# Attention steps of a two-layer kernel in another order: the sample's softmax between the prompt's two halves, and a norm's rstd taken ahead of three queued weight splits

**Profile.** One profiled execution on the slowest core, in us unless ns is written; L12 is line 12 of the kernel. 1 busy time (PEld: TensorE's weight loads), 2 busy tenths in 40 slices (PEclk: granted clock), 3 DMA queues, 4 the chain that ended last, 5 costly groups with the idle time before them and its releaser, 6 DMA issues.

```text
span 490.7 us, 13496 instructions; the slowest of 8 cores (485.4 to 490.7 us)
## 1 busy us (share of the span) xinstructions
PE 438.1 (89%) x4795; PEld 369.7 (75%) x4795; DVE 371.1 (76%) x636; ACT 294.4 (60%) x520; POOL 101.1 (21%) x168
## 2 busy tenths in 40 slices
PE   0999999997998999999999999999875889678696
PEld 0789544477875799999999999995444778578596
DVE  2864928348677556899999988788678686999877
ACT  3834251126344258777877766677557496888763
POOL 1010000020000001455555450000100002868500
PEclk9999999998999999999999999999885598998879
DMA  7997603915302226899999969999815686999994
GB/s 197 319 308 239 181 1 88 297 44 144 116 1 85 76 98 174 231 286 304 293 281 286 295 183 290 295 287 323 299 43 172 201 239 168 278 307 320 294 278 152
DMA packets 29801, 103.94 MB, mean 212 GB/s; under 512 B 4453, under 2 KB 4869, under 8 KB 29480
## 3 DMA queue, kind: packets, MB, share of 16 engines
q1 hardware_dynamic: 29240, 101.26, 68.3%
q0 software_dynamic: 496, 1.83, 1.0%
HBM read 101.19 MB, written 2.13 MB: 211 GB/s over the span
## 4 chain that ended last, share of the span: by engine, by line
PE 76%; issue 7%; DVE 6%; DMA 5%; ACT 5%; SPq 1%; DVEq 0%; ACTq 0%; POOL 0%; POOLq 0%
PE PS L320 51%; PE PS L412 9%; DMA stage<-in_w 3%; DMA xT<-in_x 3%; PE PS L637 3%; DVE wL L988 2%; PE PS L497 2%; ACT wH L737 2%; PE PS L406 2%; PE PS L499 1%; PE PS L365 1%; PE PS L458 1%; PE PS L687 1%; PE PS L698 1%; PE PS L487 1%
## 5 line engine op out<-in xcount | busy, mean ns | idle before, releaser
L988 DVE SCALAR_TENSOR_TENSOR wL<-stage,wH 128x1024 f16<-128x1024 f32 x184 | 221.2, 1223 | 27.9 <-ACT wH L737 17.1
L737 ACT ACTIVATE wH<-stage 128x1024 f16<-128x1024 f32 x184 | 188.9, 1045 | 58.8 <-DMA stage<-in_w 25.9
L320 PE MATMUL PS<-zH,wH 128*128 128x206 f16 (+1 forms) x704 | 133.8, 231 | 12.9 <-issue 8.3
L320 PE MATMUL PS<-zH,wL 128*128 128x206 f16 (+1 forms) x704 | 133.1, 231 | 0.0
L320 PE MATMUL PS<-zL,wH 128*128 128x206 f16 (+1 forms) x704 | 133.1, 230 | 0.0
L320 PEld LDWEIGHTS PS<-zH,wH 128*128 128x128 f16 x704 | 71.5, 102 | 14.9 <-issue 14.5
L320 PEld LDWEIGHTS PS<-zL,wH 128*128 128x128 f16 x704 | 71.8, 102 | 0.6
L320 PEld LDWEIGHTS PS<-zH,wL 128*128 128x128 f16 x704 | 71.2, 101 | 0.0
L320 PE MATMUL PS<-hH,wH 128*128 128x206 f16 (+1 forms) x352 | 66.1, 230 | 4.9 <-POOL hL L1473 3.0
L320 PE MATMUL PS<-hH,wL 128*128 128x206 f16 (+1 forms) x352 | 65.8, 229 | 1.4 <-issue 1.4
L320 PE MATMUL PS<-hL,wH 128*128 128x206 f16 (+1 forms) x352 | 65.7, 229 | 0.0
(11 more groups left out here) (288 smaller groups left out, 726.8 us busy)
## 6 DMA issues: line engine op xcount, KB each, us to landing
stage<-in_w SPq DMA_DIRECT2D x184, 512.0 KB, 6.3
xT<-in_x SPq DMA_DIRECT2D x3, 522.0 KB, 11.6
C<-in_cols SPq DMA_DIRECT2D x1, 1082.5 KB, 14.9
out_mem<-Cnew POOLq DMA_DIRECT2D x1, 1028.0 KB, 4.3
xT<-in_x SPq DMA_DIRECT2D x2, 261.0 KB, 7.7
C<-in_mem SPq DMA_DIRECT2D x1, 514.0 KB, 20.0
out_y<-xT SPq DMA_DIRECT2D x8, 37.0 KB, 3.3
gwS<-in_gw SPq DMA_DIRECT2D x1, 256.0 KB, 13.2
```

Source lines behind the costliest of these rows:

```text
L320: m = nc.tensor.matmul(o, unit(a, n)[:, 128 * j:128 * (j + 1)], x, start=first and k == ks[0] and i == 0, stop=last and k == ks[-1] and i ...
L737: nc.scalar.activation(unit(0, n), stage[:, n % STAGE, :], ACT.Copy, scale=WSCALE).then_inc(hi_ready, 1)
L988: stt(out=unit(1, n), in0=stage[:, n % STAGE, :], scalar=WSCALE, in1=unit(0, n), op0=ALU.mult, op1=ALU.subtract).then_inc(lo_ready, 1)
```

**Timings so far.**

| | before |
|---|---|
| runs, us | 547.9, 493.74, 494.75 (median 494.75) |
| the profiled execution, us | 492.5 |
| its span on the slowest core (core 2), us | 490.7 |
| spans of the 8 cores, us | 485.4 to 490.7 |
| busy on core 2, share of the span | PE 89%, DVE 76%, ACT 60%, POOL 21% |
| DMA over the span | 103.94 MB, mean 212 GB/s |
| chain that ended last | PE 76%, issue 7%, DVE 6%, DMA 5%, ACT 5% |

**Computes.**

```python
def swa_qkv(h, pos, w_qkv, q_norm, k_norm):
    proj = h @ w_qkv
    ...
    q = rope_partial(rmsnorm(q, q_norm).astype(jnp.float32), pos).astype(h.dtype)
    k = rope_partial(rmsnorm(k, k_norm).astype(jnp.float32), pos).astype(h.dtype)
    return q, k, v

def swa_attend(q, k, v, mask, sinks):
    ...
    s = jnp.einsum('...qkgd,...skd->...kgqs', qg, k, preferred_element_type=jnp.float32) * (SWA_HEAD_DIM ** -0.5)
    s = jnp.where(mask[..., None, None, :, :], s, -jnp.inf)
    sink = sinks.astype(jnp.float32).reshape(SWA_KV_HEADS, SWA_GROUP, 1, 1)
    m = jnp.maximum(s.max(-1, keepdims=True), sink)
    p = jnp.exp(s - m)
    denom = p.sum(-1, keepdims=True) + jnp.exp(sink - m)
    o = jnp.einsum('...kgqs,...skd->...qkgd', (p / denom).astype(v.dtype), v)
    return o.reshape(q.shape)

def reference(...):
    ...
        else:
            yp, k1, v1 = swa_prompt(hp, w_swa_qkv[j], swa_q_norm[j], swa_k_norm[j], swa_sinks[j], w_swa_out[j])
            ys, k2, v2 = swa_sample(hs, cache_swa_k[j], cache_swa_v[j], w_swa_qkv[j], swa_q_norm[j],
                                    swa_k_norm[j], swa_sinks[j], w_swa_out[j])
        xp = xp + yp
        xs = xs + ys
        hp = rmsnorm(xp, norm_ffn[i])
        hs = rmsnorm(xs, norm_ffn[i])
        fp, c1 = conv_glu(hp, zconv, w_ffn_up[i], ffn_conv_w[i], ffn_conv_b[i], w_ffn_down[i])
```

**Change tried.** ACT splits three units fewer before it takes the rstd of the attention's norm, one more right behind it, and DVE takes the other two after the keys are done. The keys are turned two units of queries earlier, and the first half's queries are turned and read by ACT before the last unit of queries. The scores come in the order first half, sample, second half, and the softmax on DVE and ACT in the same order. The probabilities of the sample are turned after those of the first half, and its mix stands before the second half's. The output projection's first two tiles take their first four feature blocks before the second half's low part is there. The calls `splits` are spread anew over the steps of ACT and DVE.

```diff
@@ -242,7 +242,7 @@
...
             "ac_tr", "ac_in", "k_in", "v_in", "ksq", "qsq", "krs", "qrs", "krss", "qrss",
-            "kn", "qn", "ktr", "ktr_in", "qtr", "qtr_in", "sc", "sc_half", "mx", "sk", "ex", "pn", "pt", "pt_in",
+            "kn", "qn", "ktr", "ktr_in", "qtr", "qtr_in", "sc", "scs", "sc_half", "pns", "pts", "pts_in", "mx", "sk", "ex", "pn", "pt", "pt_in",
             "pt_in2", "av",
...
@@ -624,6 +624,21 @@
             pe.wait_ge(fm_free, RES0["sout"])
+            def queries_turned(j):
+                pe.wait_ge(s["qn"], j + 1)
+                if j == 0:
+                    pe.wait_ge(s["masks"], 1)
+                    pe.wait_ge(s["ktr_in"], 2)
+                for g in range(GQ):
+                    m = nc.tensor.transpose(PS[:, 6 + j, N1 * g:N1 * (g + 1)],
+                                            qtok[:, 512 * j + 128 * g:512 * j + 128 * (g + 1)], ident[0:N1, 0:N1])
+                m.then_inc(s["qtr"], 1)
+                for b in range(3):
+                    nc.tensor.matmul(PS[0:QR, 3 * j + b, 0:2 * NP], ident16[0:QR, 0:QR],
+                                     mask16[0:QR, 2 * NP * b:2 * NP * (b + 1)], start=True, stop=False,
+                                     skip_group_check=True)
...
@@ -638,23 +653,13 @@
...
                     m.then_inc(unit_used, 1)
+                    if c == 1 and u == 0:
+                        keys_turned()
                     if c == 1 and u == 2:
-                        keys_turned()
-            pe.wait_ge(s["masks"], 1)
-            pe.wait_ge(dKV, 32)
-            for j in range(2):
-                pe.wait_ge(s["qn"], j + 1)
-                if j == 0:
-                    pe.wait_ge(s["ktr_in"], 2)
-                for g in range(GQ):
-                    m = nc.tensor.transpose(PS[:, 6 + j, N1 * g:N1 * (g + 1)],
-                                            qtok[:, 512 * j + 128 * g:512 * j + 128 * (g + 1)], ident[0:N1, 0:N1])
-                m.then_inc(s["qtr"], 1)
-                for b in range(3):
-                    nc.tensor.matmul(PS[0:QR, 3 * j + b, 0:2 * NP], ident16[0:QR, 0:QR],
-                                     mask16[0:QR, 2 * NP * b:2 * NP * (b + 1)], start=True, stop=False,
-                                     skip_group_check=True)
+                        queries_turned(0)
+            def pair_scores(j):
...
@@ -667,7 +672,12 @@
...
+            pair_scores(0)
+            queries_turned(1)
+            pe.wait_ge(dKV, 32)
             nc.tensor.matmul(PS[:, 6, 0:SK], ident16[:, :], smask16[:, :], start=True, stop=False, skip_group_check=True)
+            pe.wait_ge(s["qtr_in"], 4)
             for kv in range(KVH):
...
@@ -675,7 +685,9 @@
...
                                      start=False, stop=True, skip_group_check=True)
-            m.then_inc(s["sc"], 1)
+            m.then_inc(s["scs"], 1)
+            pair_scores(1)
...
@@ -700,15 +712,15 @@
...
-            for kv in range(3):
-                turn_probs(kv)
+            turn_probs(0)
+            turn_probs(1)
+            pe.wait_ge(s["pns"], 1)
+            nc.tensor.transpose(PS[:, 6, 256:384], PSm[:, 0:WIN], ident)
+            nc.tensor.transpose(PS[0:TB, 6, 384:512], PSm[:, WIN:SK], ident).then_inc(s["pts"], 1)
             mix(0)
+            turn_probs(2)
             turn_probs(3)
-            pe.wait_ge(s["pn"], 5)
-            nc.tensor.transpose(PS[:, 6, 256:384], PSm[:, 0:WIN], ident)
-            nc.tensor.transpose(PS[0:TB, 6, 384:512], PSm[:, WIN:SK], ident).then_inc(s["pt"], 1)
-            mix(1)
-            pe.wait_ge(s["pt_in"], 5)
+            pe.wait_ge(s["pts_in"], 1)
             for kv in range(KVH):
...
@@ -717,8 +729,18 @@
...
             m.then_inc(s["av"], 1)
+            mix(1)
+            def sout_part(m, ks):
+                fm(SEG0["sout"] + m, [ring(TILE0["sout"] + m)[:, 0:N1]], lambda b, k: [(hnH1, hnL1)[b][:, k, :]],
+                   first=ks[0] == 0, last=ks[-1] == KD - 1, ks=ks, blocks=ks)
+            pe.wait_ge(s["ol"], 2)
+            for m in range(2):
+                sout_part(m, range(4))
             pe.wait_ge(s["ol"], 3)
-            square("sout", lambda b, k: [(hnH1, hnL1)[b][:, k, :]], N1)
+            for m in range(KD):
+                sout_part(m, range(4, KD) if m < 2 else range(KD))
             ffn(1, N1, 2)
...
@@ -894,8 +916,9 @@
             act.preload_act_table_set("natural_log_exp_and_others")
-            splits(SEG0["kv"] + 1 + RING + LATE)
+            splits(SEG0["kv"] - 2 + RING + LATE)
             norm_rstd(1)
+            splits(SEG0["kv"] - 1 + RING + LATE)
             act.wait_ge(s["azero"], 1)
...
@@ -912,9 +935,16 @@
...
+            def queries_in(j):
+                act.wait_ge(s["qtr"], j + 1)
+                src = PS[:, 6 + j, 0:GQ * N1].rearrange("p (g t) -> p g t", g=GQ)
+                nc.scalar.activation(qP[:, j], src[:, :, 0:NQ], ACT.Copy).then_inc(s["qtr_in"], 1)
+                nc.scalar.activation(qS[:, j], src[:, :, N1 - TB:N1], ACT.Copy).then_inc(s["qtr_in"], 1)
...
             head_rstd(rsk[:, :, :], eps, s["krs"])
-            splits(SEG0["kv"] + 2 + RING + LATE)
+            splits(SEG0["kv"] + 1 + RING + LATE)
             for c in range(2):
...
@@ -922,53 +952,57 @@
...
                 if c == 0:
-                    splits(SEG0["kv"] + 3 + RING + LATE)
                     act.wait_ge(s["ktr"], 1)
...
                     nc.scalar.activation(vS[:, :], PS[0:TB, 6, 0:KVH * HD], ACT.Copy).then_inc(s["ktr_in"], 1)
+                    splits(SEG0["kv"] + 3 + RING + LATE)
+                    queries_in(0)
             splits(SEG0["aq"] + RING + LATE)
-            for j in range(2):
-                act.wait_ge(s["qtr"], j + 1)
-                src = PS[:, 6 + j, 0:GQ * N1].rearrange("p (g t) -> p g t", g=GQ)
-                nc.scalar.activation(qP[:, j], src[:, :, 0:NQ], ACT.Copy).then_inc(s["qtr_in"], 1)
-                nc.scalar.activation(qS[:, j], src[:, :, N1 - TB:N1], ACT.Copy).then_inc(s["qtr_in"], 1)
-                if j == 0:
-                    splits(SEG0["aq"] + 2 + RING + LATE)
-            for x in range(3):
-                act.wait_ge(s["mx"], x + 1)
+            queries_in(1)
+            for i, x in enumerate((0, 2, 1)):
+                act.wait_ge(s["mx"], i + 1)
                 if x < 2:
...
                                              accum_out=st[0:QR, x, 3, n:n + 1])
-                    act.wait_ge(s["sk"], x + 1)
+                    act.wait_ge(s["sk"], i + 1)
                     nc.scalar.activation(st[0:QR, x, 4, :], st[0:QR, x, 2, :], ACT.Exp).then_inc(s["ex"], 1)
-                    if x == 0:
-                        splits(SEG0["aq"] + 3 + RING + LATE)
                 else:
...
                                          accum_out=st[:, x, 3, 0:1])
-                    act.wait_ge(s["sk"], x + 1)
+                    act.wait_ge(s["sk"], i + 1)
                     nc.scalar.activation(st[:, x, 4, 0:1], st[:, x, 2, 0:1], ACT.Exp).then_inc(s["ex"], 1)
-            for kv in range(KVH):
+                    splits(SEG0["aq"] + 1 + RING + LATE)
+            def probs_high(kv):
...
                 nc.scalar.activation(PT[:, kv, 0, :], PS[:, PT_BANK[kv][0], 0:GQ * NQ], ACT.Copy).then_inc(s["pt_in"], 1)
-                if kv in (1, 2):
-                    splits(SEG0["aq"] + 3 + kv + RING + LATE)
-            act.wait_ge(s["pt"], 5)
-            nc.scalar.activation(PTS[:, 0, :], PS[:, 6, 256:384], ACT.Copy)
-            nc.scalar.activation(PTS[0:TB, 1, :], PS[0:TB, 6, 384:512], ACT.Copy).then_inc(s["pt_in"], 1)
-            for j in range(2):
-                act.wait_ge(s["av"], j + 1)
+            def mixed_high(j):
...
                                      ACT.Copy).then_inc(s["oh"], 1)
-                if j == 0:
-                    splits(SEG0["aq"] + 6 + RING + LATE)
-            act.wait_ge(s["av"], 3)
+            probs_high(0)
+            probs_high(1)
+            act.wait_ge(s["pts"], 1)
+            nc.scalar.activation(PTS[:, 0, :], PS[:, 6, 256:384], ACT.Copy)
+            nc.scalar.activation(PTS[0:TB, 1, :], PS[0:TB, 6, 384:512], ACT.Copy).then_inc(s["pts_in"], 1)
+            splits(SEG0["aq"] + 3 + RING + LATE)
+            probs_high(2)
+            probs_high(3)
+            act.wait_ge(s["av"], 1)
+            mixed_high(0)
+            splits(SEG0["aq"] + 5 + RING + LATE)
+            act.wait_ge(s["av"], 2)
             nc.scalar.activation(hnH1[:, :, N1 - TB:N1], PS[:, 7, 0:64].rearrange("p (g t) -> p g t", t=TB),
                                  ACT.Copy).then_inc(s["oh"], 1)
+            act.wait_ge(s["av"], 3)
+            mixed_high(1)
             splits(SEG0["aq"] + 7 + RING + LATE)
...
@@ -1327,28 +1362,29 @@
...
-            def soft_max(x):
-                dve.wait_ge(s["sc"], x + 1)
+            def soft_max(i, x):
                 t, cols, r = soft_rows(x)
                 if x < 2:
+                    dve.wait_ge(s["sc"], x + 1)
```

(53 more changed lines are left out.)

**After the run.** Faster: a run takes 1.1% less time than it did.

| | before | after |
|---|---|---|
| median of the runs, us | 494.25 (4 runs) | 487.92 (4 runs, 486.58 to 489.65) |
| ratio to the kernel before | 1 | 0.9886, 95% interval 0.986 to 0.9913 |
| profiled execution, its slowest core, us | 492.5, 490.7 | 488.41, 486.9 |
| mean of the eight cores' spans in the profiled execution, us | 487.98 | 483.65 |

What follows compares the result with a forecast made beforehand. It took an engine-to-engine chain between the keys' and output projection's matmuls, with ACT and DVE splits in it, as the bound. About 3 us (rstd) and 1 to 2 (softmax), against about 1, became 4.5, then 4.3 off 494.75: 490.4 us (487.0 to 495.0).

Steps and rivals of the forecast that it cites:

- about 3 us off the path, all of it, and the chain moves with it: Before the queries: PE idles 3.09 us for ACT's rstd; three splits fewer ahead save about 3 us, moving the queries' chain.
- the sum: Whole kernel: projection starting 4.5 us earlier, nearly all of it kept, so 494.75 less 4.3 gives 490.4 us.
- about the same: Softmax on DVE: despite earlier first scores, the work before the second maximum leaves its time about the same.
- about 1 us: Before the queries' end: one turn of queries and masks more, a cost of about 1 us against the gains.
- The last stretch: Before the output projection: sample's mix no longer last, two projection tiles fill the second half's wait; 1 to 2 us gained.
- Nearly all of the gain stands: Behind the projection's start: loads are released by splits that move forward with the attention, so 4.3 us reach the end.
- the 0.2 us that the forecast let go: Behind the projection's start: it was to come 4.5 us earlier, but only 4.3 us were taken off the time.
- The rival: Splits behind attention steps come later, loads stay or slip about two units, full DMA passes it on: about 498 us; no separate chance.

**Why the prediction was right in its time, with two steps mis-sized.**

All points below are means over the eight cores, in us from the end of the keys' matmuls. To turn something is to transpose it on PE. A "split" is the work of ACT and DVE on one unit of weights, a "low part" the f16 low part of the attention's result, and the "first residual" is the first addition of an output projection tile on DVE, with which the second feed-forward network's norm begins.

The forecast was 490.4 us with a range of 487.0 to 495.0 us; measured were 487.92 us at the median. Direction and range held. The gain was under-sized a little: 4.3 us were forecast, 5.6 us (4.3 to 6.9) come out of the ratio.

**The main cause is the rstd of the attention's norm, taken by ACT ahead of three weight splits instead of behind them.** With that part alone the kernel took 0.9933 of the time before (0.9915 to 0.9952), and the mean span of the cores fell by 3.28 us of the 5.28 us that the whole change gives. With everything else of the change and only this part undone, the ratio was 0.9984 (0.9962 to 1.0007). The prediction had "about 3 us off the path, all of it, and the chain moves with it", and this step is right: with only this part changed the rstd was turned 2.79 us earlier, and the first residual came 3.41 us earlier. The postponed splits cost nothing that shows there, because DVE otherwise waits for the queries (on core 2 of the kernel before for 3.41 us).

**A part of the rstd's gain was missing from the sum: the clock.** On four of eight cores the queries behind the wait ran partly at 1.2 GHz: from the turn of the rstd to their end it took 13.45 us in place of 11.77 us. Without the wait it was 11.79 us on all cores, and with only the wait put back into the changed kernel it was 14.22 us on five cores and 12.53 us on three. At the first residual the rstd alone gave 3.41 us: 2.79 us of wait and 0.62 us that are left of this.

**The softmax's order: "about the same" up to the second maximum was right.** From the turn of the rstd, the second maximum and the first probabilities come 0.99 us earlier, but most of that is the clock again: with the rstd's part alone the first probabilities come 0.61 us earlier by this count, and the order adds 0.37 us to the second maximum and 0.38 us to the probabilities. Between the second queries and the probabilities DVE does not rest. Putting the two splits back ahead of the first maximum made that maximum 2.07 us later, and behind it nothing moved but for 0.21 us by which the queries had ended earlier. So what the order gains up to there is the number of splits ahead of the probabilities (five before, three after, at 1.2 us), less the sample's maximum that now stands among them and one turn of queries with masks that is now ahead. For that turn the prediction had about 1 us; the queries ended 1.46 us later with the new order than with the rstd's part alone (13.18 us against 11.72 us).

**The last stretch was mis-sized.** The prediction gave it 1 to 2 us, had all the order's gain come from it, and let the projection start 4.5 us earlier. That is 3 us and 1.5 us; the about 1 us that it set against them is not taken off, and with it the sum would be 3.5 us. From the last probabilities to the projection's first matmul it shrank from 10.72 to 7.22 us, by 3.50 us. The projection started 6.03 us earlier. In this stretch the first half's mix and the turn of the sample's probabilities went ahead of the second half's probabilities, and the sample's mix fills a wait of PE: with the sample's mix put back to the end, PE stood idle for 1.64 us (core 0), the projection's first matmul came 0.92 us later and the first residual 1.15 us later. The other 2.6 us of the 3.50 us are 1.08 us of an early start of two projection tiles (see below) and 1.5 us that no run takes apart. The last probabilities themselves had lost 0.88 us against the rstd's part alone (31.67 us against 30.79 us), so at the first residual the whole order is worth only 0.72 us (with the rstd undone) to 0.81 us (against the rstd alone), about half of the 1.5 us.

**"Nearly all of the gain stands" was wrong at the handover and right behind it.** Of the 6.03 us by which the projection starts earlier only 4.22 us are left at its first residual. The early start of two projection tiles makes 1.08 us of the 6.03 us, and it is no gain at the first residual: with the projection taken whole again, its first matmul came 1.08 us later and the first residual did not move (0.09 us earlier). Over four runs each the mean span was 1.03 us longer with the projection whole, so something at the end is not excluded. The residual hangs on ACT and DVE, which had two splits to do behind the last low part, where before there was one. With one of the two moved into an idle time, the residual came 1.23 us earlier while the last low part came 0.12 us later. In the rows of the changed kernel the order is plain (core 6, PE, then DVE):

```profile
382.05 0.22 PE L320 MATMUL PS<-hnH,wH 128*128 128x76 f16 x1 [0.24 <-issue]
...
382.42 0.43 DVE L1402 TENSOR_TENSOR hnL<-PS,hnH 128x264 f16<-128x264 f32 x1 [0.73 <-ACT hnH L986]
383.37 2.36 DVE L1022 SCALAR_TENSOR_TENSOR wL<-stage,wH 128x1024 f16<-128x1024 f32 x2 [0.51 <-ACT wH L759]
385.64 0.23 DVE L1233 SCALAR_TENSOR_TENSOR xT<-PS,xT 128x76 f32<-128x76 f32 x1
```

The residual starts without idle time when the second split is done. In the kernel before, one split stands there, and the residual waits for PE (core 2):

```profile
387.81 0.22 DVE L1388 TENSOR_TENSOR hnL<-PS,hnH 128x64 f16<-128x64 f32 x1 [1.93 <-ACT hnH L970]
388.78 1.23 DVE L988 SCALAR_TENSOR_TENSOR wL<-stage,wH 128x1024 f16<-128x1024 f32 x1 [0.75 <-ACT wH L737]
390.18 0.24 DVE L1199 SCALAR_TENSOR_TENSOR xT<-PS,xT 128x76 f32<-128x76 f32 x1 [0.17 <-PE PS L320]
```

These two errors, 1.5 us too little at the projection's start and, with the 0.2 us that the forecast let go, 1.6 us too much handed on, nearly cancel. That the sum of 4.3 us is so close to the 4.22 us at the first residual is therefore luck. By cause the 4.22 us are 2.79 us of wait, 0.62 us of clock, which the sum did not have, and 0.81 us of order, where it had about 1.5 us.

**The rival did not come.** It was that splits put behind attention steps come later, the loads slip with them, and the full DMA stretch passes that on, for about 498 us. Instead the last split is 4.14 us earlier and the end 3.87 us. The DMA is as full in the second feed-forward network as before (1.00 at 307 GB/s). What stays open is the difference between the 3.87 us of the two profiled executions and the 5.28 us between the means over all runs (17 of the kernel before, 4 of the changed one). Of it 0.46 us lies ahead of the end of the keys, which came at 341.02 us after and 341.48 us before. No cause for the rest was sought. In the profiles of the two parts less reached the end, too: 1.90 us of the rstd's 3.41 us, and 0.14 us of the order's 0.72 us, where the mean spans over nine and ten runs fell by 3.28 us and 1.18 us.

**What to carry to other kernels.**

A small operation that the next stage's first instruction needs (here two ACT instructions of 0.4 us each) should not stand behind queued bulk work that waits for loads. The work goes into a stretch in which its engine waits anyway, and there it was free here. An earlier start of the matmuls is a gain only if the engine that takes up their first result is free by then: count to the first consumer, not to the first matmul. On an engine without a pause, as DVE here between the second queries and the probabilities, moving work among the steps did nothing, and only taking work from ahead of the step that others wait for did. And where a change lengthens or shortens a wait of PE, look at the granted clock behind it before crediting the new order with the difference.

**What the runs showed of the hardware.**

The granted clock of PE is at one of two levels, 1.00 (2.4 GHz) or 0.50 (1.2 GHz), and values in between are windows with a change inside. Windows of the changed kernel (core 6; PE busy comes first after the length, the clock third from the end):

```profile
358.00:360.70 2.70, 0.00 (x0) 0.00 (x0) 2.32 (x9) 1.49 (x3) 0.00 (x0) 1.00 0.00 0
360.70:362.60 1.90, 1.69 (x25) 1.34 (x25) 1.68 (x4) 0.82 (x4) 0.10 (x1) 0.81 0.00 0
362.60:366.00 3.40, 3.00 (x16) 2.17 (x12) 3.19 (x6) 2.96 (x17) 0.00 (x0) 0.50 0.32 64
366.00:369.80 3.80, 0.00 (x0) 0.00 (x0) 3.38 (x8) 2.31 (x8) 0.00 (x0) 0.50 1.04 337
369.80:382.00 12.20, 11.22 (x58) 7.62 (x58) 10.67 (x19) 7.46 (x20) 0.00 (x0) 0.50 0.50 140
382.00:385.50 3.50, 3.45 (x56) 3.48 (x57) 2.57 (x3) 2.21 (x3) 0.00 (x0) 0.50 0.81 219
385.50:388.00 2.50, 2.50 (x72) 2.50 (x71) 1.29 (x5) 2.03 (x6) 0.00 (x0) 0.95 0.79 229
```

The clock fell only after the idle time of 2.85 us had ended and matmuls ran again. A wait can thus cost more than its length, and not on every core: in the kernel before, after much the same 3.1 us of idle time, core 5 ran on at 2.4 GHz and core 6 went down to 1.2 GHz (for 13.45 us in place of 11.77 us from the turn of the rstd to the end of the queries). What I had not expected is the row of 12.20 us: PE is busy for 92% of it by the trace, with the attention's small f32 matmuls, and stays at 1.2 GHz. It rises only some 3.5 us into the projection's f16 matmuls (1.7 to 3.7 us on the eight cores, and 2.7 to 5.9 us in the kernel before). The Trainium skill, "TensorE: Matmul & The Clock Gate", section "Part 1: The HAM clock gate", has the same two levels and says that the throttled state is the default and that activity releases it. The two levels agree with the rows, and so does the rise in the projection. Why the clock stayed at 0.50 over the 12.20 us in which PE was busy for 11.22 us is not shown by any run here.
